# Two row slots of a gather ring given to kept gate weights, with low-rank norm and rotations moved ahead of the last routings

## The diff under test

- The gather ring has 14 slots instead of 16. `weights` gets a fifth slot, in which the first half of chunk `("gate", 0)` (4 x 128 x 512 float32, 1 MB) stays from a layer's first tile to its second, and is not loaded again in stages 1 and 3. The ring pairs that take weights before the first gathers are 7, not 8.
- `qrow` and `krow` move from `gates` to `mixers`, the scratch of the rotations to `attention`. For stage 1 the low-rank norm stands after the first four heads of stage 0's routing instead of the first six, and both rotations stand ahead of the routing of the last two heads. ACT no longer waits for the last index before it takes `qrow`.
- In stages 2 and 3, ACT instead of DVE moves the turned `x` to `hT`, and DVE does three dots before and three after the mean square. `FILLS` of stage 1 goes from (0,4,8,16,2) to (0,4,6,4,2), the first entry of stages 2 and 3 from 20 to 14.
- The bias (128 x 11 x 256 float32) is loaded in two halves: the columns that stage 0 reads where the whole was, the others after `wa` of stage 0.
- PE takes 43 instead of 40 of the 128 rows of each sum except the last.

```diff
 PARTIAL_AT = {load: i for i, load in enumerate(PARTIAL)}
-RING = 16
-W_SLOTS = 4
+RING = 14
+KEPT = ((("gate", 0), 0),)
+W_SLOTS = 4 + len(KEPT)
 W_EXTRA = RING // 2
...
-    slots, fills, olds, last, count = [], [], [], {}, {}
+    slots, fills, olds, last, count, held = [], [], [], {}, {}, set()
     second = LOAD_AT[1, "c", 0]
     lent = list(ring[W_CLEAR // 2:])
-    for n in range(len(LOADS)):
-        free = list(range(W_SLOTS)) + (list(ring) if n < second else lent)
+    for n, (s, name, part) in enumerate(LOADS):
+        free = [z for z in range(W_SLOTS) if z not in held] + (list(ring) if n < second else lent)
         slot = min(free, key=lambda z: last.get(z, -1))
+        if (name, part) in KEPT:
+            slot = W_SLOTS - len(KEPT) + KEPT.index((name, part))
+            if s % TILES:
+                held.remove(slot)
+                slots.append(slot)
+                fills.append(count[slot])
+                olds.append(None)
+                last[slot] = n
+                continue
+            held.add(slot)
         if n >= second and slot in lent:
             lent.remove(slot)
...
 IN_FIRST_ROUTE = (1, 2, 2)
-FILLS = ((0, 0, 0, 0, 0), (0, 4, 8, 16, 2), (20, 12, 14, 10, 2), (20, 12, 14, 10, 2))
+FILLS = ((0, 0, 0, 0, 0), (0, 4, 6, 4, 2), (14, 12, 14, 10, 2), (14, 12, 14, 10, 2))
+FIRST_DOTS = 3
 ADDS = (6, 3, 10, 4, 10)
 GATE_PARTS = (1, 2, 3, 4, 5, 6, 7, 8)
-PE_LIST = tuple(range(48, PICKS, 2))
+PE_LIST = tuple(range(48, 96, 2)) + tuple(k for k in range(96, PICKS) if k % 5 in (1, 3, 4))
 PE_LAST = tuple(range(1, PICKS, 4))
...
-        at = GATE_CHUNKS * BANK - 2 * C_HEADS * C_QK - 4 * 7 * 16
-        assert at >= 2 * BANK
-        qrow, at = gates[:, at:at + C_HEADS * C_QK], at + C_HEADS * C_QK
-        krow, at = gates[:, at:at + C_HEADS * C_QK], at + C_HEADS * C_QK
-        rot = gates[:, at:at + 4 * 7 * 16]
+        qrow, at = mixers[:, at:at + C_HEADS * C_QK], at + C_HEADS * C_QK
+        krow, at = mixers[:, at:at + C_HEADS * C_QK], at + C_HEADS * C_QK
+        assert at <= 20 * P
+        rot = attention[:, 0, 0:4 * 7 * 16]
         cT = cT.rearrange("p (c t) -> p c t", c=3)
         qrow, krow = (z.rearrange("p (h c) -> p h c", h=C_HEADS) for z in (qrow, krow))
...
+            def load_bias(first):
+                for p0 in range(0, P, COPIES):
+                    shifted = bass.AP(tensor=table_dram.tensor, offset=P - 1 - p0 + first,
+                                      ap=[[DISTS - 1, COPIES], [COPIES * DISTS, BIAS_HEADS + 1], [1, P]])
+                    sp.dma_start(bias[p0:p0 + COPIES, :, first:first + P], shifted).then_inc(bias_in, 16)
             def load_piece(s, name, part):
+                if s % TILES and (name, part) in KEPT:
+                    return
                 n = LOAD_AT[s, name, part]
                 if W_OLD[n] is not None:
...
             sp.wait_ge(table_out, 16)
-            for p0 in range(0, P, COPIES):
-                shifted = bass.AP(tensor=table_dram.tensor, offset=P - 1 - p0,
-                                  ap=[[DISTS - 1, COPIES], [COPIES * DISTS, BIAS_HEADS + 1], [1, SEQ]])
-                sp.dma_start(bias[p0:p0 + COPIES, :, :], shifted).then_inc(bias_in, 16)
+            load_bias(P)
             load_weights(0, ('gate', 1))
             load_ffn_params(0)
...
+                        load_bias(0)
             sp.wait_ge(h2_copied.sem, h2_copied.at(STAGES - 1))
             sp.dma_start(gffn[:, :], bcast(g_final)).then_inc(gfinal_in, 16)
...
                 t = s % TILES
                 now = slice(t * P, (t + 1) * P)
-                if s != 1:
+                if s == 0:
                     root(s, 0, 1)
-                if s == 1:
+                if s > 0:
                     for i in range(2):
                         b = bank_of(s, HT0 + i)
                         act.wait_ge(proj_ready.sem, proj_ready.at(s, HT0 + i))
                         for c in range(4):
-                            last = copy(hT[:, 4 * i + c, :], proj[b][:, c * P:(c + 1) * P], gains[:, 0, 0, 4 * i + c:4 * i + c + 1])
+                            last = copy(hT[:, 4 * i + c, :], proj[b][:, c * P:(c + 1) * P], gains[:, s // TILES, 0, 4 * i + c:4 * i + c + 1])
                         last.then_inc(proj_free[b], 1)
+                if s > 1:
+                    root(s, 0, 1)
                 norm = rms[:, 0:1]
...
+                if s == 1:
+                    root(s, 1, 2)
                 evac(s, BV, vB[:, t, :], scale=norm)
                 evac(s, BKT, kTB[:, :, now])
-                if s == 1:
-                    root(s, 1, 2)
                 if s > 1:
                     picks_exp(s - 1)
                 evac(s, CT, cT[:, :, :])
                 evac(s, G0, gates[:, 0:BANK], scale=norm)
-                if s == 1:
-                    picks_exp(s - 1)
-                    act.wait_ge(index_ready.sem, index_ready.at(s - 1, HEADS - 1))
                 for i in range(2):
                     evac(s, CQ0 + i, qrow[:, 3 * i:3 * i + 3, :], scale=C_QK ** -0.5)
                 for i in range(2):
...
+                if s == 1:
+                    picks_exp(s - 1)
                 nk = (t + 1) * P
                 for i in range(GROUPS + 2):
...
-            def first_norm(s):
+            def first_norm(s, fill):
                 l, t = divmod(s, TILES)
                 if s < TILES:
                     dve.wait_ge(x_in, 16 * (t + 1))
-                else:
-                    dve.wait_ge(pe_sum_used, 2 * (s - TILES + 1))
                 if s == 0:
                     dve.wait_ge(gains_ps, 1)
                     V.tensor_copy(gains[:, :, :, :].rearrange("p l j c -> p (l j c)"), psT[:, 0:DEPTH * 2 * KC])\
                         .then_inc(gains_sb, 1)
                     turned_x(s, HT0, 0)
+                fill.part(FIRST_DOTS)
                 mean_square(stat[:, 0:1], xs[:, t, :], mixers[:, 0:D], D).then_inc(mean_ready.sem, 1)
-                if s > 1:
-                    turned_x(s, HT0, 0)
+                fill.part(FIRST_DOTS)
                 dve.wait_ge(root_ready.sem, root_ready.at(s, 0))
                 V.reciprocal(rms[:, 0:1], stat[:, 4:5]).then_inc(rms_ready.sem, 1)
...
+            def rotate(t, x1, x2, o1, o2, heads):
+                n = heads * 16
+                r = [rot[:, j, 0:n].rearrange("p (h c) -> p h c", h=heads) for j in range(4)]
+                cos, sin = (rope[:, t, j, 0:n].rearrange("p (h c) -> p h c", h=heads) for j in range(2))
+                for dst, a, f in ((r[0], x1, cos), (r[1], x2, sin), (r[2], x1, sin), (r[3], x2, cos)):
+                    noted(V.tensor_tensor(dst, a, f, ALU.mult))
+                settle()
+                noted(V.tensor_tensor(o1, r[0], r[1], ALU.subtract))
+                return V.tensor_tensor(o2, r[2], r[3], ALU.add)
+            def rotated_keys(s):
+                if s == 0:
+                    dve.wait_ge(consts_in, 48)
+                c0 = Q_RANK + KV_RANK
+                one = lambda ap: ap.rearrange("p (h c) -> p h c", h=1)
+                link(rotate(s % TILES, one(crow[:, c0:c0 + 16]), one(crow[:, c0 + 16:c0 + 32]),
+                            one(krot[:, 0:16]), one(krot[:, 16:32]), 1))
+                dve.wait_ge(proj_ready.sem, proj_ready.at(s, BKT))
+                V.tensor_copy(krow[:, :, HD:C_QK], krot[:, :].unsqueeze(1).to_broadcast([P, C_HEADS, ROPE]))\
+                    .then_inc(krope_ready.sem, 1)
+            def rotated_queries(s):
+                for i in range(2):
+                    dve.wait_ge(proj_free[bank_of(s, CQ0 + i)], freed(s, CQ0 + i))
+                q1, q2 = qrow[:, :, HD:HD + 16], qrow[:, :, HD + 16:C_QK]
+                rotate(s % TILES, q1, q2, q1, q2, C_HEADS).then_inc(qrope_ready.sem, 1)
             def dense_first(s, fill):
                 l, t = divmod(s, TILES)
                 nk = (t + 1) * P
                 if s != 1:
-                    first_norm(s)
+                    first_norm(s, fill)
                 if s == 0:
                     lambdas()
...
-                if s == 0:
-                    dve.wait_ge(consts_in, 48)
-                def rotate(x1, x2, o1, o2, heads):
-                    n = heads * 16
-                    r = [rot[:, j, 0:n].rearrange("p (h c) -> p h c", h=heads) for j in range(4)]
...
-                        noted(V.tensor_tensor(dst, a, f, ALU.mult))
-                    settle()
-                    noted(V.tensor_tensor(o1, r[0], r[1], ALU.subtract))
...
                 if s > 0:
                     picks_softmax(s - 1)
-                for i in range(2):
-                    dve.wait_ge(proj_free[bank_of(s, CQ0 + i)], freed(s, CQ0 + i))
-                q1, q2 = qrow[:, :, HD:HD + 16], qrow[:, :, HD + 16:C_QK]
-                rotate(q1, q2, q1, q2, C_HEADS).then_inc(qrope_ready.sem, 1)
+                if s != 1:
+                    rotated_queries(s)
                 fill.part(fills[3])
                 for i in range(GROUPS + 2):
@@ -937,8 +970,8 @@
```

(25 more changed lines are left out.)

## What the kernel has to compute

```python
h = rmsnorm(x, g_mix[l])
proj = h @ w_in[l]                       # (256, 1024) @ (1024, 6176), float32
a_qkv, b_q, b_k, b_v, c_q, c_kv, c_kr, gates = split_in_proj(proj)
y_a = dilated_attention(...)             # logits + bias by distance
y_b = diff_attention(...)                # logits + bias by distance
cq = rmsnorm(c_q, g_cq[l]) @ w_uq[l]     # low-rank rows of mixer C
ckv = rmsnorm(c_kv, g_ckv[l]) @ w_ukv[l]
q_rope = apply_rope(q_rope, cos, sin); k_rope = apply_rope(c_kr, cos, sin)
y_c = mla_attention(...)
g = sigmoid(gates)                       # three gates of 1024 columns
x = x + (g0 * (y_a @ w_a) + g1 * (y_b @ w_b) + g2 * (y_c @ w_c)) @ w_out[l]

h2 = rmsnorm(x, g_ffn[l])
# routing: per row and head, top 16 of 128 twice, then top 16 of the 256 sums
act = gelu(einsum('tkd,td->tk', u[idx], h2))        # idx: (256, 8 heads * 16)
x = x + einsum('tk,tkd->td', gate * act, v_e[idx])  # rows of 1024 float32
```

## The kernel as it stood

| what | value |
|---|---|
| median of 3 runs | 1821.17 us (1820.47 to 1823.35) |
| profiled execution, its own time | 1821.37 us |
| span of the profile | 1819.6 us |
| PE / DVE / ACT / POOL busy share of the span | 62% / 80% / 13% / 54% |
| moved by DMA | 703.07 MB, mean 386 GB/s |
| of it gathered rows (POOL's queue) | 536.94 MB |
| of it the other queue (weights, bias, x) | 165.43 MB |
| chain that ended last: DMA / DVE / PE | 40% / 40% / 8% |

### One profiled run, no edit

The page is one execution under the profiler, slowest core; times in us unless marked ns, Lnnn a source line. Parts: engine busy times, 40 slices in busy tenths (PEclk is TensorE's granted clock), DMA queues, the critical chain, the costliest instruction groups (busy, mean ns, idle before and its releaser), DMA issues.

```text
span 1819.6 us, 11089 instructions
## 1 busy us (share of the span) xinstructions
PE 1120.1 (62%) x2767; PEld 496.8 (27%) x2767; DVE 1456.6 (80%) x2817; ACT 241.7 (13%) x541; POOL 981.6 (54%) x1028
## 2 busy tenths in 40 slices
PE   8988844756767676662777767664667730004664
PEld 4444421332322232231332233332332210001111
DVE  1133999998779983888978996589889999997777
ACT  1230111121011001112011100211201100001010
POOL 0000536665547662555546675355556777777773
PEclk9989976877789888885889988977689975557666
DMA  9985999999999999999999999999999999999997
GB/s 331 321 313 166 365 395 344 410 405 407 404 406 409 401 389 403 408 406 408 407 404 409 386 383 404 405 410 404 408 404 409 409 381 410 409 410 409 410 409 288
DMA packets 220307, 703.07 MB, mean 386 GB/s; under 512 B 19682, under 2 KB 32818, under 8 KB 220244
## 3 DMA queue, kind: packets, MB, share of 16 engines
q0 software_dynamic: 147456, 536.94, 74.8%
q1 hardware_dynamic: 72787, 165.43, 24.6%
HBM read 700.97 MB, written 1.32 MB: 386 GB/s over the span
## 4 chain that ended last, share of the span: by engine, by line
DMA 40%; DVE 40%; PE 8%; issue 5%; POOL 4%; SPq 2%; ACT 1%; DVEq 0%; POOLq 0%; ACTq 0%
DMA rows<-peer_v,index 17%; DMA rows<-peer_u,index 13%; DVE acc L753 12%; DVE rows L743 12%; DMA weights<-w_in 8%; PE proj L1228 6%; POOL rows L531 4%; PE proj L1215 1%; DVE gates L1126 1%; DVE gates L1127 1%; DVE gates L1124 1%; SPq L451 1%; DMA rows<-w_in 1%; DVE topi L1071 1%; DVE topi L1078 1%
## 5 line engine op out<-in xcount | busy, mean ns | idle before, releaser
L531 POOL DMA_INDIRECT rows<-peer_u,index x512 | 489.9, 957 | 517.9 <-DVE rows L743 242.9
L743 DVE SCALAR_TENSOR_TENSOR rows<-rows,acc 128x1024 f32<-128x1024 f32 x512 | 603.4, 1215 | 59.2 <-DMA rows<-peer_u,index 54.8
L531 POOL DMA_INDIRECT rows<-peer_v,index x512 | 491.5, 960 | 293.3 <-DVE acc L753 164.6
L753 DVE SCALAR_TENSOR_TENSOR acc<-rows,coef,acc 128x1024 f32<-128x1024 f32 x352 | 452.7, 1286 | 99.3 <-DMA rows<-peer_v,index 76.5
L1228 PE MATMUL proj<-weights,hT 128*128 128x512 f32 (+2 forms) x880 | 450.2, 667 | 70.2 <-DMA weights<-w_in 57.3
L1425 PE MATMUL psT<-rows,attention 128*128 128x512 f32 x304 | 192.7, 719 | 314.1 <-ACT attention L552 169.2
L1228 PEld LDWEIGHTS proj<-weights,hT 128*128 128x128 f32 x880 | 189.2, 223 | 303.6 <-issue 202.8
L1425 PE MATMUL psO<-rows,attention 128*128 128x512 f32 x304 | 179.2, 675 | 0.0
L1425 PEld LDWEIGHTS psT<-rows,attention 128*128 128x128 f32 x304 | 49.7, 205 | 456.8 <-DMA rows<-peer_v,index 286.0
L552 ACT ACTIVATE attention<-ident,coef 128x128 f32<-128x128 f32 x152 | 58.0, 399 | 335.6 <-PE psO L1425 331.4
L1358 PE MATMUL psT<-ident,attention 128*128 128x128 f32 x96 | 23.2, 349 | 126.7 <-DVE recip L979 55.7
(11 more groups left out here) (171 smaller groups left out, 860.9 us busy)
## 6 DMA issues: line engine op xcount, KB each, us to landing
weights<-w_in SPq DMA_DIRECT2D x60, 1024.0 KB, 16.7
weights<-w_pq SPq DMA_DIRECT2D x16, 1024.0 KB, 15.6
weights<-w_in SPq DMA_DIRECT2D x16, 768.0 KB, 12.5
rows<-w_in SPq DMA_DIRECT2D x12, 1024.0 KB, 15.8
weights<-w_out SPq DMA_DIRECT2D x12, 1024.0 KB, 15.7
rows<-peer_u,index POOLq DMA_INDIRECT x512, 14.8
rows<-peer_v,index POOLq DMA_INDIRECT x512, 16.8
rows<-w_in SPq DMA_DIRECT2D x8, 768.0 KB, 7.4
```

Source lines behind the costliest of these rows:

```text
L531: pool.indirect_dma_start(rows[:, slot, :], None, (peer_u, peer_v)[phase], bass.IndirectOffsetOnAxis(ap=index[:, s % 2, k:k + 1], axis=0))\
L743: V.scalar_tensor_tensor(out=rows[:, slot, :], in0=rows[:, slot, :], scalar=1.0, in1=acc[:, :], op0=ALU.mult, op1=ALU.mult, accum_out=acts ...
L753: V.scalar_tensor_tensor(out=after, in0=rows[:, slot, :], scalar=coef[:, k:k + 1], in1=before, op0=ALU.mult, op1=ALU.add).then_inc(rows_us ...
```

## Measured

The edit hardly moved the run time (-0.44%).

The changed kernel takes 1813.87 us (median of 5 runs, 1812.0 to 1815.04) against 1821.17 us before (median of 5 runs, 1820.18 to 1823.35). The ratio is 0.9956 with a 95% interval of 0.9945 to 0.9966: faster by 0.44%. The profiled execution took 1812.7 us, its span is 1810.9 us.

The account below looks back on a forecast made before the run. The prediction took transfers to bound the kernel from stage 1 on, and also up to 70 us before the first gathers. Its terms, 5.2 + 4 + 2.5 + 1 - 2, gave about 11 us gained: 1810 us, between 1799 and 1820.

Parts of the forecast that it names:

- Two pieces of 1 MB less: Where DMA is full, two 1 MB pieces are no longer loaded: 2.1 MB at 403 GB/s, 5.2 us gained.
- The fall of DMA's rate at 260 to 300 us: DMA falls to 328 and 325 GB/s, 7.6 us lost; with DVE busy, half counted as regained, 4 us.
- The bias in halves: Before the first gathers, bias transfers run at half rate; halving gains between 1.9 and about 5.5 us, taken as 2.5.
- The start of stages 2 and 3: Short DMA falls like 356 GB/s at 630 us, of which dots beside the norm give back about 1 us.
- The smaller ring: Two ring slots less: less in flight when DVE stops taking rows, one weight slot less in stage 0; 2 us charged.
- the trade: Ring of 14, fifth weight slot and kept half gate chunk: 5.2 us gained for bytes, 2 us charged for the ring.
- The feared other side: Ring of 14 runs dry each routing and stage change, 22 us lost, 1832 us; slower by over 0.2% had chance 0.10.

## Looking back

### Why the prediction was right in time, and where its sum was not

The prediction gave 1810 us, between 1799 and 1820, faster by over 0.2% with a chance of 0.8. Measured were 1813.87 us against 1821.17 us, ratio 0.9956 (0.9945 to 0.9966): 7.3 us less, or 8.0 us by the ratio, where the sum had about 11.

The main cause of the gain is that 2.1 MB are no longer moved, in a kernel in which DMA is at or near its highest rate for most of the time (403 to 406 GB/s from 340 to 700 us, 409 from 1500 to 1760), and that the new order of work keeps the smaller ring from eating this up. With the same slots, ring and order but the half chunk loaded again, the kernel took 1821.93 us, ratio 1.0004: the gain was gone. With the ring of 14 and the kept half chunk but the old order it took 1823.11 us, ratio 1.0007: no gain either. With the new order but a ring of 16, four weight slots and nothing kept it took 1820.48 us, ratio 0.9994 (0.9985 to 1.0004): hardly any gain. Both are needed.

The traces show what ties them together. The new order puts stage 1's rotation of the queries ahead of the routing of stage 0's last two heads, and its input comes from PE right behind the gate chunk whose first half is kept. In the changed kernel DVE does not wait for it. With the half chunk loaded again DVE stands idle for 3.8 us, and with nothing kept and four slots for 6.7 us; the coefficients for stage 0's weighted sums then come at 422.8 and 426.0 us instead of 418.7. So the kept half does two things: it takes bytes away, and it has the weights there when the moved work asks for them.

- **Two pieces of 1 MB less, 5.2 us: held, as a lower bound.** The trace shows 2.09 MB less, 5.1 us at 410 GB/s. Loading them again cost 8.7 us (ratio 1.0004 against 0.9956). Beyond the bytes, the prediction left out the wait of 3.8 us just told: it makes most of the 4.1 us by which the coefficients come later (422.8 against 418.7 us), while the bytes of one piece are only 2.6 us. This rests on one profile of each kernel.
- **The fall of DMA's rate at 260 to 300 us, of which the new order of stage 1 was to win 4 of 7.6 us: right in size, in this company.** The half was taken because DVE was busy 39.1 of the 40 us. In the changed kernel DMA moves 394 and 347 GB/s there instead of 328 and 325, 1.8 MB or 4.3 us more. The coefficients for the first sums come only 1.3 us earlier, but what is moved then need not be moved later. With stage 1's old order put back, and the ring, the slots and the kept half as changed, the kernel took 1818.1 us, 4.4 us more.
- **The bias in halves, 2.5 us: the size stood, the reading behind it was wrong.** The prediction said that PE waits 16.64 us for weights behind the bias. That is the length of a transfer in the chain of waits, not of PE's idle time: PE worked on for most of it and stood idle for 2.35 us, and with half the bias not at all. The packets of half the length took half the time each (52 instead of 105 ns in the median of the two traces' packets), so the first load fell by 4.8 us of transfer time (1408 packets on 16 engines, 9.5 to 4.7 us), near the upper bound of 5.5 us that the prediction gave, but PE could use no more than the 2.35. With the bias loaded whole the kernel took 1817.03 us, 2.9 us more (ratio 0.9972 against 0.9956). Of the eight kernels profiled, the five with halves have the first index of the routing 1.2 us sooner on average than the three without. With the bias whole DVE also waits 1.6 us for the root in stage 1's low-rank norm, which the new order had put earlier, and at most 0.5 us in the kernels with this order and the halves. What little is left of the 2.9 us stays open.
- **The start of stages 2 and 3, 1 us for the dots beside the norm: perhaps too small, and a term was left out.** From 600 to 660 us DMA moves 406 instead of 389 GB/s, 1.0 MB or 2.5 us in this one change of stage. With PE summing 40 rows of each sum as before instead of 43, and all else as changed, it is 380 GB/s, and the kernel takes 1814.47 us (ratio 0.9969, 2.4 us more than the changed kernel by the ratio, 0.6 us by the median). So much of the higher rate comes from the three rows more that PE sums per stage, a part of the change to which the prediction gave no term; in time their worth is not clear of noise, as the intervals (0.9959 to 0.9979 and 0.9945 to 0.9966) overlap. What the dots beside the norm give by themselves was not tried.
- **The smaller ring, 2 us: too small by itself.** With the ring of 14 and the kept half in the old order, 5.1 us of bytes went and the time rose by 1.3 us, so ring and slots cost about 6.4 us there. From 185 to 420 us DVE waited 3.0 us for gathered rows instead of 0.5, and from 600 to 660 us DMA fell to 364 GB/s where the kernel before held 389.

The step that failed is the sum itself, that the terms add up. The prediction counted 7.5 us for the new order (4, 2.5 and 1) and 3.2 us for the trade (5.2 less 2). Measured by itself the new order gave 1.1 us, and the trade by itself lost 1.3 us. Together they gave 8.0 us by the ratio. Nor do the parts add up from the other side: put back one at a time, the loads, stage 1's old order, the whole bias and PE's 40 rows cost 8.7, 4.4, 2.9 and 2.4 us, 18.4 in all, of a gain of 8.0. So that single terms come near what their part cost in this company (4 and 4.4, 2.5 and 2.9) does not bear out the sum, and that the total came within 4 us is in part luck: the trade and the new order were priced as if each worked alone. The prediction had no term for DVE waiting on the rotation that was moved ahead, 6.7 us with the order alone and nothing in the changed kernel. How much of the joint gain this wait explains, beside what the order saves of the smaller ring's cost, was not measured apart.

The feared other side, a ring of 14 that runs dry at every routing and makes 1832 us, did not come; even in the old order the smaller ring cost about 6.4 us, less than a third of the 22 us feared.

A rule of the Trainium skill bears on the bias. "DMA: Bandwidth & Descriptors", section "Why small descriptors are slow (HBM only)", has a fixed overhead for each packet. In this case's traces a large one does not show between 512 and 1024 bytes, with medians of 52 and 105 ns, and a small one could not be told: over all kernels the medians of this load lie at 40 to 52 ns for halves and at 93.5 to 105 ns for the whole. They do show that these packets are slow for their bytes, as 2048-byte packets of the weights took 88 ns in a full stretch. The bias packets start at addresses shifted by one element from row to row, and the section "How a descriptor splits into AXI transactions" of the same page says that a start off a 256-byte boundary makes the first transaction fetch bytes that are not used. By it a shifted packet of 1024 bytes takes five transactions instead of four, an estimate of at most a quarter more. The measured price per byte is 2.1 to 2.4 times that of the 2048-byte packets, and the measurement decides; these runs do not tell what the rest is.

### What to carry to other kernels

In a kernel that holds DMA at its highest rate, divide the bytes by that rate first: bytes that are no longer moved are the term that can be sized ahead, and all else is a question of the rest. A shorter ring and a new order are not priced apart: try each alone, since here either alone gave nothing (ratios 1.0007 and 0.9994) and both gave 0.9956. Work that is moved ahead on one engine stops that engine where its input is late, so the wait ahead of the moved instruction is the first thing to read after (0, 3.8 and 6.7 us here, as the weights were there or not). A transfer in the chain of waits is no measure of an engine's idle time (16.64 us in the chain, 2.35 us of idle PE here); the idle time ahead of the instruction that it released is.

### What was not expected of the hardware

Packets of 1 KB that read the bias from HBM at shifted addresses took 105 ns in the median, more than packets of 2 KB of weights (88 ns in a full stretch), and cutting them in half halved their time (52 ns). Cutting these transfers shorter cost no transfer time: both halves took 9.6 us of the 16 engines, the whole 9.5.

The highest rate over long stretches was 409 to 410 GB/s on this one core. "DMA: Bandwidth & Descriptors", section "Measured (HBM→SBUF, 128 partitions, SWDGE, issued from GpSimd)", in the Trainium skill has 425 GB/s for a transfer of 16 MB on a core alone; the gathers here were 0.52 MB each, and no run reached it.
